# A state-space scan beside stick-breaking attention: the inward rotation moved from VectorE to GpSimd, and the matmul order of a head changed

### Which function is being tuned?

```python
def stick_breaking_attention(q, k, v):          # 8 heads, blocks of queries
    z = jnp.einsum('bhqd,bhkd->bhqk', qb, kh) * scale
    log_1mb = jnp.where(mask, jax.nn.log_sigmoid(-z), 0.0)
    later = lax.cumsum(log_1mb, axis=3, reverse=True) - log_1mb
    w = jnp.where(mask, jnp.exp(jax.nn.log_sigmoid(z) + later), 0.0)
    return jnp.einsum('bhqk,bhkd->bhqd', w, vh)

def s5_ssm(u, ...):
    bu_r = jnp.einsum('blgh,gph->blgp', uf, bbr)
    bu_i = jnp.einsum('blgh,gph->blgp', uf, bbi)
    # x[t] = a * x[t-1] + bu[t], complex, a = mag * exp(i*theta)
    _, _, xr, xi = lax.associative_scan(combine, (a_r, a_i, bu_r, bu_i), axis=1)
    y = einsum(xr, c_re) - einsum(xi, c_im)
```

### Which lines change?

Three things are changed in the loop.

The inward rotation (turn_in) leaves VectorE. ScalarE copies the state input from PSUM into a new buffer BU, in two instructions behind the weights of each head, and GpSimd makes the four products and two sums in six instructions of 128x512. VectorE's scan waits for them (turned).

On VectorE, the carry between segments is made by four instructions instead of two of two columns, and waits for both scans; the forward rotation is made by six instructions of 512 columns instead of two of 1024 and two of 512.

On TensorE, values is made for the same head behind its arguments, and state_out(h-1) moves ahead of the arguments: logits(h), state_in(h+1), state_out(h-1), arguments(h), values(h).

```diff
--- before.py
+++ after.py
@@ -367,10 +367,12 @@
 
         BX = sb("BX", [P, 2, 4, P], offset=arena + 68864)
         PX = sb("PX", [P, 2, KC, 64], offset=arena + 67840)
-        DTM = sb("DTM", [P, 2, NX], offset=ha_at + 24576)
+        BU = sb("BU", [P, 2, NX], offset=ha_at + 24576)
         IN = sb("IN", [P, 2, 2, NX], offset=ha_at + 28672)
+        PTM = sb("PTM", [P, NX], offset=ha_at + 36864)
         ZZ = sb("ZZ", [P, 2, NX], offset=ha_at + 38912)
         XX = sb("XX", [P, 2, NX], offset=ha_at + 43008)
+        DTM = sb("DTM", [P, NX], offset=ha_at + 47104)
         RSG = sb("RSG", [P, 3, NX], offset=arena + 61440)
         XQ = sb("XQ", [P, KC, NX], offset=arena + 16384)
         SQ3 = sb("SQ3", [P, 2, NX], offset=arena + 32768)
@@ -380,7 +382,7 @@
         XT = sb("XT", [P, 2, 2, NX], offset=arena + 49152)
         VB = sb("VB", [P, 2, NT], offset=arena + 61440)
 
-        (R_DT, R_MAG, R_TH, R_COS, R_SIN, R_FR, R_FI, R_W0C, R_W7N, R_W7C, R_W7S, R_T0, R_T1, R_T2, R_T3, R_AR,
+        (R_DT, R_MAG, R_TH, R_COS, R_SIN, R_FR, R_FI, R_W0C, R_W0S, R_W7C, R_W7S, R_T0, R_T1, R_T2, R_T3, R_AR,
          R_AI) = range(17)
 
         def prm(i, c=None):
@@ -631,6 +633,27 @@
             pool.sem_inc(S("turns_ready"), 1)
             lows(T_TURNS + 14, T_OUT2 + AHEAD)
 
+            def seg(x):
+                return x.rearrange("p (s n) -> p s n", n=P)
+
+            for c in range(KC):
+                tc = TC[:, c, :].unsqueeze(1).to_broadcast([P, 4, P])
+                ts = TS_[:, c, :].unsqueeze(1).to_broadcast([P, 4, P])
+                re, im = IN[:, c % 2, 0, :], IN[:, c % 2, 1, :]
+                if c == 0:
+
+                    pool.wait_ge(S("bt_ready"), 4)
+                    pool.wait_ge(S("tile_done"), T_OUT2)
+                pool.wait_ge(S("bu_read"), c + 1)
+                if c >= 2:
+                    pool.wait_ge(S("scanned"), c - 1)
+                tt(seg(PTM[:, :]), seg(BU[:, 0, :]), tc, ALU.mult)
+                link(tt(seg(re), seg(BU[:, 1, :]), ts, ALU.mult))
+                link(tt(re, re, PTM[:, :], ALU.add))
+                tt(seg(PTM[:, :]), seg(BU[:, 0, :]), ts, ALU.mult)
+                link(tt(seg(im), seg(BU[:, 1, :]), tc, ALU.mult))
+                tt(im, im, PTM[:, :], ALU.subtract).then_inc(S("turned"), 1)
+                pool.wait_ge(S("turned"), c + 1)
             lows(T_OUT2 + AHEAD, LAST_TILE)
 
 
@@ -1174,7 +1197,7 @@
                 if h + 1 < KC:
                     state_in(h + 1)
                 if h:
-                    values(h - 1)
+                    state_out(h - 1)
                 for i in (3, 2, 1, 0):
                     pe.wait_ge(S("sb_softplus"), 4 * h + 4 - i)
                     for j in range(i, 4):
@@ -1182,11 +1205,6 @@
                                        SPB[:, SB_OFF[j]:SB_OFF[j] + NX - j * P], start=False, stop=True,
                                        skip_group_check=True)
                     mm.then_inc(S("sb_args"), 1)
-                if h:
-                    state_out(h - 1)
-
-            def values(h):
-                p = slice(64 * (h % 2), 64 * (h % 2) + 64)
                 if h % 2 == 0 and h:
                     pe.wait_ge(S("sb_out"), h // 2)
                 for i in (3, 2, 1, 0):
@@ -1200,7 +1218,6 @@
                 if h == 0:
                     state_in(0)
                 stick(h)
-            values(SB_HEADS - 1)
 
             def mix_sum(k):
 
@@ -1735,6 +1752,15 @@
                 act.activation(BT[:, g // 2, 4 * (g % 2):4 * (g % 2) + 4, :],
                                PS[:, 4 + g % 2, :].rearrange("p (c n) -> p c n", n=P), ACT.Copy).then_inc(S("bt_ready"), 1)
 
+            def state_in(c):
+                act.wait_ge(S("bu_done"), c + 1)
+                if c:
+                    act.wait_ge(S("turned"), c)
+                for i in range(2):
+                    a = act.activation(BU[:, i, :], PS[:, 4 + i, :], ACT.Copy)
+                a.then_inc(S("bu_read"), 1)
+
+            state_in(0)
             for h in range(SB_HEADS):
 
                 ab = AB[:, h % 2]
@@ -1756,6 +1782,8 @@
                     act.wait_ge(S("sb_args"), 4 * h + 4 - i)
                     act.activation(ab[:, SB_OFF[i]:SB_OFF[i] + NX - i * P], PS[:, i, i * P:NX],
                                    ACT.Exp).then_inc(S("sb_weights"), 1)
+                if h + 1 < KC:
+                    state_in(h + 1)
 
             def mix_square(k):
                 if k == 0:
@@ -2571,61 +2599,39 @@
             t = T_OUT2
 
             def seg(x):
-                return x.rearrange("p b (s n) -> p (b s) n", n=P)
-
-            def mark(ins):
-
-                linked[0] += 1
-                ins.then_inc(S("dve_link"), 1)
-                return linked[0]
-
-            def done(n):
-
-                dve.wait_ge(S("dve_link"), n)
-
-            def table(x, c):
-                return x[:, c, :].unsqueeze(1).to_broadcast([P, 8, P])
-
-            dve.wait_ge(S("turns_ready"), 1)
-            link(dve.tensor_scalar(prm(R_W7N), prm(R_W7S), -1.0, None, ALU.mult))
-
-            def turn_in(c):
-
-                into = IN[:, c % 2]
-                dve.wait_ge(S("bu_done"), c + 1)
-                dve.tensor_tensor(seg(DTM[:, :, :]), seg(PS[:, 4:6, :]), table(TS_, c), ALU.mult)
-                link(dve.tensor_tensor(seg(into), seg(PS[:, 4:6, :]), table(TC, c), ALU.mult))
-                dve.sem_inc(S("bu_read"), 1)
-                dve.tensor_tensor(into[:, 0], into[:, 0], DTM[:, 1, :], ALU.add)
-                link(dve.tensor_tensor(into[:, 1], into[:, 1], DTM[:, 0, :], ALU.subtract))
+                return x.rearrange("p (s n) -> p s n", n=P)
 
             def state(c):
 
+                dve.wait_ge(S("turned"), c + 1)
+                dve.wait_ge(S("turns_ready"), 1)
                 mag = prm(R_MAG, c).to_broadcast([P, P])
-                first = [0.0, 0.0]
-                carried = 0
+                wc, ws = prm(R_W7C, c), prm(R_W7S, c)
+                start = [0.0, 0.0]
                 for s in range(4):
                     o = slice(s * P, (s + 1) * P)
-                    if s:
-                        done(carried)
-                    re, im = (mark(dve.tensor_tensor_scan(ZZ[:, i, o], mag, IN[:, c % 2, i, o], first[i], ALU.mult, ALU.add))
-                              for i in range(2))
+                    for i in range(2):
+                        a = dve.tensor_tensor_scan(ZZ[:, i, o], mag, IN[:, c % 2, i, o], start[i], ALU.mult, ALU.add)
+                    link(a)
                     if s < 3:
-                        zr, zi = (ZZ[:, i, (s + 1) * P - 1:(s + 1) * P] for i in range(2))
-                        done(re)
-                        turned = mark(dve.tensor_scalar(prm(R_T0)[:, 0:2], PRM[:, R_W7C:R_W7C + 2, c], zr, None, ALU.mult))
-                        done(turned)
-                        carried = mark(dve.scalar_tensor_tensor(prm(R_T1)[:, 0:2], PRM[:, R_W7N:R_W7N + 2, c], zi,
-                                                                prm(R_T0)[:, 0:2], ALU.mult, ALU.add))
-                        first = [prm(R_T1, 0), prm(R_T1, 1)]
-                done(im)
+                        re, im = (ZZ[:, i, (s + 1) * P - 1:(s + 1) * P] for i in range(2))
+                        dve.tensor_tensor(prm(R_T0, 0), im, ws, ALU.mult)
+                        link(dve.tensor_tensor(prm(R_T0, 1), im, wc, ALU.mult))
+                        dve.scalar_tensor_tensor(prm(R_T1, 0), re, wc, prm(R_T0, 0), ALU.mult, ALU.subtract)
+                        link(dve.scalar_tensor_tensor(prm(R_T1, 1), re, ws, prm(R_T0, 1), ALU.mult, ALU.add))
+                        start = [prm(R_T1, 0), prm(R_T1, 1)]
+                dve.sem_inc(S("scanned"), 1)
+                tc = TC[:, c, :].unsqueeze(1).to_broadcast([P, 4, P])
+                ts_ = TS_[:, c, :].unsqueeze(1).to_broadcast([P, 4, P])
                 if c:
                     dve.wait_ge(S("y_done"), c)
-                dve.tensor_tensor(seg(DTM[:, :, :]), seg(ZZ[:, :, :]), table(TS_, c), ALU.mult)
-                link(dve.tensor_tensor(seg(XX[:, :, :]), seg(ZZ[:, :, :]), table(TC, c), ALU.mult))
-                dve.tensor_tensor(XX[:, 0, :], XX[:, 0, :], DTM[:, 1, :], ALU.subtract)
-
-                dve.scalar_tensor_tensor(XX[:, 1, :], XX[:, 1, :], -1.0, DTM[:, 0, :], ALU.mult,
+                dve.tensor_tensor(seg(XX[:, 0, :]), seg(ZZ[:, 0, :]), tc, ALU.mult)
+                link(dve.tensor_tensor(seg(DTM[:, :]), seg(ZZ[:, 1, :]), ts_, ALU.mult))
+                link(dve.tensor_tensor(XX[:, 0, :], XX[:, 0, :], DTM[:, :], ALU.subtract))
+                dve.tensor_tensor(seg(DTM[:, :]), seg(ZZ[:, 0, :]), ts_, ALU.mult)
+                link(dve.tensor_tensor(seg(XX[:, 1, :]), seg(ZZ[:, 1, :]), tc, ALU.mult))
+
+                dve.scalar_tensor_tensor(XX[:, 1, :], XX[:, 1, :], -1.0, DTM[:, :], ALU.mult,
                                          ALU.subtract).then_inc(S("states"), 1)
                 dve.wait_ge(S("states"), c + 1)
 
```

(3 more changed lines are left out.)

### What does the profiler show before the change?

One profiled execution on the slowest core, in us unless ns is written; L12 is line 12 of the kernel. 1 busy time (PEld: TensorE's weight loads), 2 busy tenths in 40 slices (PEclk: granted clock), 3 DMA queues, 4 the chain that ended last, 5 costly groups with the idle time before them and its releaser, 6 DMA issues.

```text
span 2585.1 us, 31873 instructions
## 1 busy us (share of the span) xinstructions
PE 2443.3 (95%) x11898; PEld 2080.2 (80%) x11898; DVE 1492.1 (58%) x2047; ACT 901.3 (35%) x1411; POOL 1059.2 (41%) x809
## 2 busy tenths in 40 slices
PE   7999889999999999699999999997899889999999
PEld 7999789999999997466788888776654666788887
DVE  7756867746465645988542124379598343543433
ACT  3222333312131325577542233343434343322322
POOL 1524132534353422287544466445300332444444
PEclk7999999999999999799999999998999899999999
DMA  6333112323233331312223322232300221232323
GB/s 238 131 114 129 36 58 82 131 98 130 98 114 114 115 98 50 104 40 57 70 82 98 98 92 88 82 110 87 105 1 1 66 66 40 83 98 90 100 95 106
DMA packets 68854, 232.22 MB, mean 90 GB/s; under 512 B 8048, under 2 KB 10992, under 8 KB 68592
## 3 DMA queue, kind: packets, MB, share of 16 engines
q1 hardware_dynamic: 68720, 230.35, 27.3%
HBM read 219.57 MB, written 2.10 MB: 86 GB/s over the span
## 4 chain that ended last, share of the span: by engine, by line
PE 75%; DVE 9%; issue 7%; POOL 5%; ACT 2%; DMA 1%; SPq 0%; POOLq 0%; DVEq 0%; ACTq 0%
PE PS L675 53%; PE PS L693 8%; POOL HL L552 5%; PE PS L716 2%; DVE RD L2430 2%; PE PS L1181 1%; PE PS L645 1%; PE PS L1170 1%; PE PS L1005 1%; DVE SM L2414 1%; DVE OG L2255 1%; PE PS L1281 1%; PE PS L1194 1%; PE PS L1146 1%; PE PS L773 0%
## 5 line engine op out<-in xcount | busy, mean ns | idle before, releaser
L552 POOL TENSOR_TENSOR HL<-RAW,HL 128x512 fp32r<-128x512 f32 x614 | 892.9, 1477 | 1381.5 <-ACT HL L1324 1381.3
L675 PE MATMUL PS<-HA,HL 128*128 128x512 f32 (+2 forms) x2592 | 554.1, 366 | 12.3 <-DVE VS L2532 4.7
L675 PE MATMUL PS<-HID,HL 128*128 128x384 f32 (+1 forms) x2832 | 562.1, 359 | 1.3 <-DVE HID L2000 1.3
L675 PEld LDWEIGHTS PS<-HID,HL 128*128 128x128 f32 x2832 | 509.5, 188 | 52.1 <-DVE HID L2000 1.7
L675 PE MATMUL PS<-HB,HL 128*128 128x512 f32 (+2 forms) x2592 | 539.6, 360 | 0.0
L675 PEld LDWEIGHTS PS<-HA,HL 128*128 128x128 f32 x2592 | 465.6, 190 | 79.3 <-issue 27.4
L675 PEld LDWEIGHTS PS<-HB,HL 128*128 128x128 f32 x2592 | 463.9, 188 | 50.5
L1324 ACT ACTIVATE HL<-RAW 128x1024 fp32r<-128x1024 f32 x307 | 323.3, 1054 | 488.0 <-PE PS L675 382.6
L2056 DVE CUSTOM_DVE_ANT_0 ADJ<-ADA,CB 128x1024 f32<-128x1024 f32 x160 | 263.4, 1646 | 15.5 <-DMA ADA<-adastream 5.7
L1976 DVE SCALAR_TENSOR_TENSOR X<-PS,MOD,X 128x256 f32<-128x256 f32 (+1 forms) x160 | 80.7, 546 | 289.0 <-PE PS L675 275.2
L2005 DVE TENSOR_TENSOR T<-T 128x768 f32<-128x768 f32 (+1 forms) x64 | 71.2, 1112 | 200.3 <-ACT T L1385 200.1
(11 more groups left out here) (378 smaller groups left out, 2628.0 us busy)
## 6 DMA issues: line engine op xcount, KB each, us to landing
RAW<-wstream SPq DMA_DIRECT2D x307, 512.0 KB, 3.7
ADA<-adastream SPq DMA_DIRECT2D x80, 512.0 KB, 4.1
EARLY<-adastream SPq DMA_DIRECT2D x16, 512.0 KB, 14.5
QB<-QH SPq DMA_DIRECT2D x32, 128.0 KB, 2.3
X<-x_in SPq DMA_DIRECT2D x8, 384.0 KB, 6.3
QC<-QL SPq DMA_DIRECT2D x16, 128.0 KB, 2.3
out<-X SPq DMA_DIRECT2D x8, 256.0 KB, 3.1
X<-mem SPq DMA_DIRECT2D x1, 1024.0 KB, 5.8
```

The lines of the kernel that those rows point to most:

```text
L552: a = pool.tensor_tensor(HL[:, t % RING, 1, half], RAW[:, t % RAW_RING, half], HL[:, t % RING, 0, half].bitcast(F32), ALU.subtract)
L675: mm = pe.matmul(PS[:, bk, 0:hi - lo], w[:, wp, k * P:(k + 1) * P], a[:, ap, lo:hi], start=(k == 0 and (wp, ap) == (0, 0)), stop=(k == nk ...
```

### How long did it take before?

| | before |
|---|---|
| median of 3 runs | 2589.61 us (2586.89 to 2592.24) |
| profiled execution | 2586.89 us, its span 2585.1 us |
| busy: TensorE / its weight load | 95% / 80% of the span |
| busy: VectorE, GpSimd, ScalarE | 58%, 41%, 35% |
| the loop of eight heads | from about 1864 to 1985 us of the span |

### What was expected?

The prediction took TensorE to bind the eight-head loop, its pieces following without a gap at 14.86 us per head. Its terms, 2.9 + 1.6 - 1.7 = +2.8 us on the time before, gave 2592.4 us, range 2587 to 2602.

### What happened to the run time?

The kernel now needs 0.97% more time.

The changed kernel takes 2614.48 us (median of 4 runs, 2607.74 to 2617.01) against 2589.69 us before (2586.89 to 2592.24): a ratio of 1.0097, 95% interval 1.0083 to 1.0111. It is slower by about 25 us; 2592.4 us was forecast, with 2602 as the upper end. The profiled execution took 2614.8 us, its span is 2613.0 us against 2585.1 us.

What follows compares the result with a forecast made beforehand.

Steps and rivals of the forecast that it cites:

- +2.8 us: Eight-head loop: summed effect of TensorE's new order, 2.9 + 1.6 - 1.7 us.
- The step that failed: Eight-head loop: moving the inward rotation takes nothing off the path; VectorE gets shorter beside a full TensorE.
- The 1.2 us: VectorE in the loop: uncoupled carries and half-width products hand back about 1.2 us per head, an estimate.
- The rival: Loop: GpSimd needs 2.5 us per product, 16.7 us per head, kernel about 2607 us; no own chance, slower 0.30.
- the 9.2 us: GpSimd per head: six products at about 1.48 us with waits, under 15.3, ready just before VectorE asks.
- The reordering: TensorE's loop order: state_in and state_out, 3.44 us, no longer cover the 3.7 us chain; +2.8 us in sum.
- +0.5 per head: Each head: arguments 4.7, values 2.3, logits 4.6, chain 3.7, together 15.3 us; times six, +2.9.
- 1.6 once behind the first logits: First pair of heads: values(0) stands ahead of logits(1), so arguments of head 1 begin about 1.6 us later.
- The 1.7 us: Behind head 7: state_out(6) no longer stands ahead of values(7), which returns 1.7 us.

### Why was the prediction wrong?

**The main cause of the measured time is contention between VectorE and GpSimd.** The prediction forecast no measurable change (+2.8 us); the kernel became 25 us slower, ratio 1.0097. The change acts in a loop of eight steps, one attention head and one chunk of states each, and gives the rotation of VectorE's scan input to six GpSimd instructions per head. TensorE makes there, among other things, the arguments of the attention weights (out of VectorE's softplus) and state_out, the output of the chunk that VectorE has scanned and rotated forward. With these six instructions taken out of the changed kernel, and all else of the change kept (the states are then computed on zeros), the ratio is 1.0024: about 0.73% of 2590 us, some 19 us, come with these instructions, uncertain by some 5 us; by the medians alone (2592.57 against 2590.55 us) it is 23 us. And it needs no dependence: six products per head on a scratch buffer, added to the kernel before, made it 36 us slower (2627.03 against 2590.55 us). Memsets on GpSimd of the same busy time cost nothing (ratio 1.0003). So it is not GpSimd being at work, or writing SBUF, that holds VectorE up. The memsets read nothing and the products read two operands of SBUF, so the reading is the likely part; no run changed it alone. On VectorE's side, an operation with one input in PSUM (the softplus, 1.68 us for four that began beside GpSimd's, 1.69 alone) was not drawn out.

This agrees with the Trainium skill, SBUF — State Buffer, section Who interferes with whom: a VectorE instruction with two SBUF inputs contends with a GpSimd instruction that reads SBUF, and not with one that only writes it. The same section lets tensor_scalar take a two-port form that contends with GpSimd as well, which fits the 0.20 us that became 0.36 beside the memsets; no run here shows in which form it ran.

**The step that failed: VectorE's durations beside GpSimd.** The prediction held that VectorE gets shorter beside a full TensorE, less about 1.2 us per head for the narrower forms, and so put its wait on the path at nothing. This takes VectorE's durations from a trace in which GpSimd is idle in this loop; there a chunk of states (scans and forward rotation) takes 8.3 us (1877.10 to 1885.40 in its chain of waits). The 1.2 us were right: without GpSimd beside it the chunk takes 9.6 us in the changed kernel. Beside the six GpSimd instructions it takes 15.4 us, because a 0.69 us product becomes 1.46 to 1.75 us. That happens in every second head, and there state_out, which now stands ahead of the arguments, waits for it, and TensorE with it.

**The rival named the wrong victim.** The strongest way to a slower time that the prediction named was that GpSimd would need 2.5 us for a product and set the pace; by its estimate the kernel would take 2607 us, 7 below the measured time, and that nearness is chance, as the mechanism was another. GpSimd took 1.4 to 1.8 us, 9.5 us for all six (1914.52 to 1924.01), near the 9.2 us that the prediction added up, and its result was in time. The engine that kept running on the path was the one that was slowed: VectorE.

**A second term was missing: TensorE's clock.** The prediction priced TensorE at full clock throughout. After 3.9 us without a matmul state_out ran at a granted clock of 0.50, 1.2 GHz, and took 3.78 instead of 1.72 us; with four such places (3.54, 3.78, 3.75, 3.78 us, together 8.0 us above four times 1.72) and slower arguments behind them (4.33, 4.96, 5.00 and 5.44 us against 4.53) that is some 9 to 10 of the 26.4 us of the stage. It follows from the wait: over the loop the granted clock is 0.91 in the changed kernel and 0.99 in the one without GpSimd's instructions, where only the end of the loop runs below full clock. The Trainium skill, TensorE: Matmul & The Clock Gate, Part 1, describes this gate, which passes half of the pulses after idling; the rows agree on both levels.

**The reordering was priced well, except at its end.** The prediction's +2.8 us were +0.5 per head for a chain of ScalarE and VectorE that TensorE no longer covers, 1.6 once behind the first logits, and 1.7 back behind head 7. Without GpSimd's instructions a head takes 15.33 us from arguments to arguments, where 15.3 was predicted and 14.86 is the time before. The arguments of head 1 start 1.5 us later behind the first logits (23.6 against 22.1 us), where 1.6 was predicted. The 1.7 us that were to come back behind head 7 did not: with no state_in to do, TensorE idled, its clock fell (0.73 granted), and the last arguments took 6.39 instead of 4.71 us. So the order with the rest of the change costs 4.4 us in the stage by that trace, and not 2.8. With the rotation left on VectorE, the new order alone took 2596.58 us against 2590.55, more than 2.8 us too, as VectorE then has 14 us of work per head and state_out waits for it in some heads. With the old order and the rotation on GpSimd it was 2611.68 us, 21 above before: the order is not what the 25 us hang on.

**It could be read before.** The trace of the kernel before has VectorE and GpSimd at work together in another stage, with GpSimd subtracting the high halves of weights. The timeline of before, 560 to 640 us; columns are start us, us, engine, line, operation, with lines of both engines:

```profile
578.58 0.96 DVE L2000 TENSOR_TENSOR HID<-T,HID 128x768 fp32r<-128x768 f32 x1
...
579.46 8.54 POOL L552 TENSOR_TENSOR HL<-RAW,HL 128x512 fp32r<-128x512 f32 x4 [14.89 <-ACT HL L1324]
...
584.91 1.93 DVE L2000 TENSOR_TENSOR HID<-T,HID 128x768 fp32r<-128x768 f32 x1
```

The same VectorE product takes 0.96 us ahead of GpSimd's subtractions and 1.93 us beside them, and four subtractions take 8.54 us where two alone take 2.54 (at 562.03 us), so four would take 5.1. The prediction read only the mean of GpSimd's group (1477 ns), where its median is 1294 and its longest 3137 ns.

Left open: what share of the 25 us the narrower forms on VectorE have by themselves. With their carries a segment takes 1.54 us instead of 1.27 (scan pairs at 1912.88 and 1914.42; before at 1908.62 and 1909.89), but they were not run alone.

### What carries over to other kernels?

Work given from VectorE to GpSimd is not free by being off the path: products on GpSimd held up VectorE operations whose inputs both lie in SBUF, and memsets did not. Before moving such work, look in the trace for the same VectorE operation alone and beside GpSimd, and price it at the longer time. The engine to worry about is the one that stays on the path, not the one that takes the work over. And where an engine in front of TensorE becomes later by some microseconds, add the half clock behind the wait; here it cost about 2 us at each state_out.

### What did the runs show of the hardware?

- A VectorE operation of two columns, 0.2 us alone, took 1.2 to 1.3 us beside GpSimd products of 1.26 us, and ended within 0.02 us of a product's end: it waits for the end of the running instruction, however small it is itself. A pair of 128-column scans went from 0.86 to 2.91 us.
- With long operations on both sides they take turns: VectorE's 0.69 us became 1.46 to 1.75, and GpSimd's 1.26 became about 1.6. With short VectorE operations GpSimd kept its 1.26 us and VectorE bore the whole wait.
- Fifteen memsets of 0.53 us per head on GpSimd moved neither the scans (456 ns) nor the time (2588.97 us against 2588.91).
- The trace shows such a wait as a longer VectorE instruction and not as idle time before it: the products of 1.46 to 1.75 us follow each other with less than 0.1 us between them, and the list of waits shows none of VectorE for GpSimd.
